# Two transformer blocks with routed experts on one core: gate weights computed behind the first selection, round 0's weight slots handed back in halves, the next router's small loads issued last

## The chip, the cores and the metric

The kernel runs on one core of one Trainium2 chip. The metric is the device time of one execution in microseconds, of which the kernel before has three. A core has TensorE (PE, with its weight loads as PEld), VectorE (DVE), ScalarE (ACT), GpSimd (POOL) and SyncE (SP), which here only issues transfers, and 16 DMA engines that move data between HBM and SBUF.

## The reference

Two blocks of two layers each over 256 tokens of width 1024, all in float32. Block one has an RWKV-7 layer and a dilated attention layer, block two has two layers of mixed attention. Each of the four layers ends in a routed mixture of 32 experts (4 groups of 8; top-1 group, top-2 experts in it). The change touches only this part, which is, cut to what matters:

```python
def hier_moe(h, router_g, router_g_b, router_e, router_e_b, w_gate, w_up, w_down):
    xt = h.reshape(-1, d)                                   # 256 x 1024
    g_logits = (xt @ router_g + router_g_b)
    g_prob = jax.nn.softmax(g_logits, axis=-1)
    _, g_top = lax.top_k(g_logits, 1)
    p_group = jnp.take_along_axis(g_prob, g_top, axis=-1)
    e_logits = jnp.einsum('td,gde->tge', xt, router_e) + router_e_b
    e_sel = jnp.take_along_axis(e_logits, g_top[:, :, None], axis=1)[:, 0]
    top_v, top_i = lax.top_k(e_sel, TOP_K_INNER)            # 2 of 8
    top_w = jax.nn.softmax(top_v, axis=-1) * p_group
    inner = jnp.sum(jax.nn.one_hot(top_i, 8) * top_w[..., None], axis=1)
    gates = jax.nn.one_hot(g_top[:, 0], 4)[:, :, None] * inner[:, None, :]
    for gi in range(N_EXPERT_GROUPS):
        hid = silu(einsum('td,edf->tef', xt, w_gate[gi])) * einsum('td,edf->tef', xt, w_up[gi])
        hid = hid * gates[:, gi, :, None]
        out = out + einsum('tef,efd->td', hid, w_down[gi])
```

Each expert has three weight matrices of 1 MB, so one layer's experts are 96 transfers of 1 MB each.

## The kernel before, in words

**Phases.** The program is a row of blocks (`nc.Block`). Inside a block each engine runs its own stream; at its end all five engines meet at a barrier, and the next block starts when the last of them is there, SP included. A layer's mixture of experts is `to_features_phase` (normalise and transpose), `route_phase` (layers 0 and 1) or `gate_route_phase` (layers 2 and 3, where the same routing runs beside a projection of 48 matmuls), `experts_phase`, and in layers 0 and 1 `moe_sums_phase`.

**Routing.** `route_parts` holds the pieces. PE makes the logits (L1971), turns the features back into rows (`turn_rows`, L1978; ACT moves them with L2007), and later counts with ten small matmuls which place each token has at its expert (`ranks`, L1989). `start_sums` (L1997) puts the residual into the banks in which the layer's output is summed. `choose` is a chain of small operations on DVE, each waiting for the one before: it selects the group and the two experts, computes the gate weights (L2065 to L2084), waits for the ranks, and makes from them the tables `key`, `gate`, `spare`, `count` and `over` (L2086 to L2115) that the experts' phase reads. `keep_awake` is a run of matmuls on the identity whose result nobody reads (L758).

**Experts.** They run in 11 rounds (`ROUNDS`), three experts to a round, plus one place lent to an expert with too many tokens. In a round PE gathers the tokens (`take_tokens`, L2324), multiplies them by the gate and up matrices (`first_layer`, L2366, 64 matmul records), turns the hidden values, multiplies by the down matrices (`second_layer`, L2384) and scatters the result (L2396). DVE builds the selecting matrices (`build`, L2501 and L2503) and moves tokens and results.

**Weights.** `plan_streams` writes out the order of all transfers of the kernel as units of up to 1 MB. `make_core` gives each unit one of 24 slots of 8 KB per partition; `k.freed` says for each unit which semaphore and count hands its slot back. `issue` (L361) walks the plan on SP: it waits for the slot to be free and issues the transfer, in order. `ahead` goes on past the current phase as far as the slots allow, so the end of an experts' phase issues the first units of the next weights. A round's gate and up slots are handed back together after the last matmul of its `first_layer`, its down slots after `second_layer`.

**Small loads.** `load_router` (L1918) loads the weights and biases of the next layer's router: 10 small transfers ahead of a layer of block one, 4 ahead of a layer of block two. They are issued first in `experts_phase`, ahead of `ahead`. After its transfers SP reads the overflow count from SBUF (`overflow`), and its part of the block ends.

Of the kernel before, what the change touches and what calls it, by code (L numbers as in the profile page):

```python
# [8 lines left out]

# [22 lines left out]
FIRSTS, SECONDS = 7, 6  # L32
RING = 2048
# [185 lines left out]
def make_core(nc, ctx, a):  # L219
# [27 lines left out]
    def sem(name):  # L247
# [3 lines left out]
    k.used, k.used_second = sem("units_used"), sem("second_layers_used")  # L251
    k.vec_chain = Chain(sem("vector_chain"))
# [29 lines left out]
    (k.route_logits, k.route_turned, k.route_ranks, k.route_steps, k.route_exp, k.route_rows, k.route_constants,  # L282
     k.embed_turned, k.embed_ready, k.gates_ready, k.sums_seeded) = (
        Signal(sem(name)) for name in (
            "route_logits", "route_turned", "route_ranks", "route_steps", "route_exponents", "route_rows", "route_constants",
            "embed_turned", "embed_ready", "gates_ready", "sums_seeded"))
# [14 lines left out]
    k.slots, k.last, k.rounds, ring = [], [-1] * BESIDE.stop, [0] * BESIDE.stop, range(SLOTS)  # L301
    k.at, k.freed, k.turn = {}, [], {}
    for name, units, *tags in plan_streams(a):
# [15 lines left out]
        def take(at, sem_, count):  # L319
            k.slots.append((at, k.last[at], k.rounds[at]))  # L320
            k.last[at] = len(k.slots) - 1
            k.rounds[at] += 1
            k.freed.append((sem_, count))

        if len(tags) == 2:
# [24 lines left out]
def issue(k, sp, upto):  # L350

    for n in range(k.issued, min(upto, len(k.plan))):
        src = k.plan[n]
        size = int(np.prod(src.shape[1:]))
        at, had, _ = k.slots[n]
        dst = k.store[:, at * SLOT:at * SLOT + size]
        if len(src.shape) == 3:
            dst = dst.rearrange("p (k n) -> p k n", k=src.shape[1])
        if had >= 0:
            sp.wait_ge(*k.freed[had])  # L360
# [22 lines left out]
def landed(k, pe, n):  # L383

    at, _, rounds = k.slots[n]
    pe.wait_ge(k.landed[at], 16 * (rounds + 1))
# [1534 lines left out]
def route_parts(k, i, logits_at, ranks_at):  # L1921
# [15 lines left out]
    k.xm = c.take(TILES * D).rearrange("p (t s m) -> p t s m", t=TILES, s=K8)  # L1937
    k.moe_end = c.at
    before, ones = (c.take(P) for _ in range(2))
    chosen, rank, gates, over = (v3(c.take(TILES * EX), TILES, EX) for _ in range(4))  # L1940
    peak = c.take(1)
    totals, limit, above, pick, order_ = (c.take(EX) for _ in range(5))
    slots_of, theirs = (v3(c.take(2 * EX), 2, EX) for _ in range(2))
    largest, spare = c.take(ROUNDS), v3(c.take(2 * ROUNDS), 2, ROUNDS)
# [1674 lines left out]
```

## Time and profile before

| | us |
|---|---|
| three runs: median (lowest to highest) | 2425.26 (2423.19 to 2428.99) |
| the profiled execution, its time | 2422.5 |
| its span in the trace | 2420.8 |
| PE busy in the span | 2212.5 (91%) |
| DVE busy | 876.8 (36%) |
| ACT busy | 404.7 (17%) |
| moved from HBM | 598.46 MB, 248 GB/s over the span |

The profiled execution is one run of its own, 2.8 us below the median of the three. All times in the rows further down are microseconds from the start of its span. The experts' phases begin at 507.6, 1125.0, 1650.2 and 2182.6.

### The profile page before, as it was taken

Reading aid. Unit: us, or ns where it says so; the run is one execution under the profiler, and the core shown is the slowest. Engines: PE = TensorE matmul, PEld = TensorE weight load, DVE = VectorE, ACT = ScalarE, POOL = GpSimd, SP = SyncE. Lnnn points to the kernel's source line nnn. Section 1 sums busy time; section 2 is a strip of 40 time slices with the busy share of each in tenths; the row PEclk is TensorE's granted clock in tenths of the full one; section 3 lists DMA queues with packets and bytes.
Section 4 is the critical chain, followed back from the end, with each engine's and each line's share of the span. In section 5 each row is a group of like instructions: output and inputs, shape, how many; then the busy total and the mean of one; then the engine's idle time right before and its main releaser. Section 6 shows DMA issues by size and latency. Waiting matters only on the chain. (4 is left out here: it accounts for less than half of the span.)

```text
span 2420.8 us, 38035 instructions
## 1 busy us (share of the span) xinstructions
PE 2212.5 (91%) x16241; PEld 1313.2 (54%) x16241; DVE 876.8 (36%) x1736; ACT 404.7 (17%) x729; POOL 22.1 (1%) x114
## 2 busy tenths in 40 slices
PE   5978998889988999998998899989998899899996
PEld 3748888564438668666443455445443455444442
DVE  5877886632114111324221262133111352132112
ACT  1023332010001000321000123121001224021001
POOL 0000000000000000000000000000000000000000
PEclk8989998799999999999999999999999899999998
DMA  9900000899996665126999633466999433567996
GB/s 377 357 1 3 3 3 23 334 365 420 420 418 238 220 225 192 70 80 277 421 421 419 209 122 122 184 256 266 422 421 412 140 124 120 195 275 301 421 421 250
DMA packets 139912, 602.05 MB, mean 249 GB/s; under 512 B 34840, under 2 KB 37976, under 8 KB 84960
## 3 DMA queue, kind: packets, MB, share of 16 engines
q1 hardware_dynamic: 126912, 591.66, 62.2%
q10 hardware_dynamic: 12576, 7.89, 1.2%
q8 instruction: 135, 2.21, 0.4%
q14 instruction: 33, 0.27, 0.0%
q0 software_dynamic: 256, 0.02, 0.0%
HBM read 598.46 MB, written 1.05 MB: 248 GB/s over the span
## 5 line engine op out<-in xcount | busy, mean ns | idle before, releaser
L2366 PE MATMUL ps<-store 128*32 128x512 f32 (+1 forms) x2816 | 322.9, 612 | 32.7 <-DMA store<-in_moe_w_up 17.4
L3125 PE MATMUL ps<-store,x_features 128*128 128x512 f32 x704 | 321.3, 600 | 4.8 <-PEq L2948 2.5
L416 PE MATMUL ps<-store 128*128 128x512 f32 x480 | 215.1, 609 | 10.9 <-PEq L767 7.9
L2366 PEld LDWEIGHTS ps<-store 128*32 128x32 f32 x2816 | 89.9, 112 | 235.1 <-issue 231.9
L3125 PEld LDWEIGHTS ps<-store,x_features 128*128 128x128 f32 x704 | 127.7, 191 | 136.6 <-issue 134.4
L2324 PEld LDWEIGHTS ps<-store 128*128 128x128 f32 x1408 | 162.9, 192 | 35.1 <-issue 24.7
L2324 PE MATMUL ps<-store 128*128 128x128 f32 x1408 | 165.7, 275 | 8.9 <-DVE store L2501 7.1
L448 PE MATMUL ps<-x_features,store 128*128 128x256 f32 x768 | 166.8, 379 | 0.9 <-PEq L767 0.9
L2384 PE MATMUL ps<-store 128*32 128x512 f32 (+1 forms) x1408 | 159.5, 593 | 4.2 <-issue 2.3
L416 PEld LDWEIGHTS ps<-store 128*128 128x128 f32 x480 | 93.1, 196 | 128.6 <-issue 128.5
L2396 PE MATMUL ps<-store 128*128 128x512 f32 x352 | 159.1, 594 | 0.0
L448 PEld LDWEIGHTS ps<-x_features,store 128*128 128x128 f32 x768 | 145.8, 190 | 22.9 <-issue 3.3
L2548 DVE TENSOR_TENSOR store<-ps,store 128x256 f32<-128x256 f32 x44 | 18.7, 425 | 348.4 <-ACT store L2466 348.4
L416 PE MATMUL ps<-store,x_features 128*128 128x512 f32 x320 | 144.7, 611 | 0.0
L2384 PEld LDWEIGHTS ps<-store 128*32 128x32 f32 x1408 | 44.0, 110 | 111.1 <-issue 110.8
L416 PEld LDWEIGHTS ps<-store,x_features 128*128 128x128 f32 x320 | 62.2, 196 | 77.5 <-issue 77.3
L2513 DVE COPY store<-ps 128x512 f32<-128x512 f32 x44 | 30.5, 692 | 198.3 <-PE ps L2324 198.0
L2396 PEld LDWEIGHTS ps<-store 128*128 128x128 f32 x352 | 63.3, 189 | 69.5 <-issue 67.9
L2466 ACT ACTIVATE store<-ps 128x256 f32<-128x256 f32 x44 | 16.9, 385 | 423.2 <-PE ps L2366 423.2
L2445 ACT ACTIVATE store<-ps 128x512 f32<-128x512 f32 x44 | 26.3, 597 | 318.5 <-PE ps L2324 318.5
L466 DVE SCALAR_TENSOR_TENSOR gate_rows<-store,condition,gate_rows 128x1024 f32<-128x1024 f32 x49 | 62.9, 1285 | 16.3 <-DMA store<-in_ada_w 11.9
L1339 PE MATMUL ps<-store 64*64 64x64 f32 x1536 | 56.3, 226 | 10.0 <-DVEq L1752 9.6
(431 smaller groups left out, 2319.7 us busy)
## 6 DMA issues: line engine op xcount, KB each, us to landing
store<-in_moe_w_gate SPq DMA_DIRECT2D x64, 1024.0 KB, 17.0
store<-in_moe_w_up SPq DMA_DIRECT2D x64, 1024.0 KB, 18.7
store<-in_moe_w_down SPq DMA_DIRECT2D x64, 1024.0 KB, 21.6
store<-in_w_exp_gate SPq DMA_DIRECT2D x64, 1024.0 KB, 14.9
store<-in_w_exp_up SPq DMA_DIRECT2D x64, 1024.0 KB, 16.9
store<-in_w_exp_down SPq DMA_DIRECT2D x64, 1024.0 KB, 18.2
store<-in_ada_w SPq DMA_DIRECT2D x48, 1024.0 KB, 13.9
store<-in_w_in SPq DMA_DIRECT2D x40, 1024.0 KB, 5.0
```

The source lines that it names most:

```text
L416: mm = pe.matmul(k.ps[:, set_ * 4 + tile * 2 + h, 0:n], xT[:, s, tile * P:(tile + 1) * P], w[:, kk, c0:c0 + n], start=(s == 0), stop=(s == ...
L448: mm = pe.matmul(k.ps[:, set_ * 4 + m // 2, (m % 2) * T:(m % 2 + 1) * T], w[:, kk, m * P:(m + 1) * P], xT[:, s, :], start=(s == 0 and m % ...
L466: link(vec.scalar_tensor_tensor(out=acc, in0=w[:, kk], scalar=k.cond[:, s:s + 1], in1=acc, op0=MUL, op1=ADD))
L1339: mm = pe.matmul(k.ps[half(cp), bank_, o * CH:(o + 1) * CH], lhsT(half(cp), o), rhs(half(cp), o), start=first and o == 0, stop=True, skip_ ...
L2324: mm = pe.matmul(k.ps[:, 4 + s // 4, (s % 4) * P:(s % 4 + 1) * P], k.xm[:, tile, s], slots[:, tile].rearrange("p w n -> p (w n)"), start=( ...
L2366: mm = pe.matmul(v3(k.ps[w * CAP:(w + 1) * CAP, 6, :], 2, F), xe[:, q % 2, s, w], both[:, :, s * F:(s + 1) * F], start=(s == 0), stop=(s = ...
L2384: mm = pe.matmul(k.ps[w * CAP:(w + 1) * CAP, 4 + h, :], hidT[:, q % 2, r, w * CAP:(w + 1) * CAP], both[:, r, h * HALF:(h + 1) * HALF], sta ...
L2396: pe.matmul(k.ps[:, 2 * tile + h, :], gatedT[:, q % 4, tile * P:(tile + 1) * P], out[:, h * HALF:(h + 1) * HALF], start=False, stop=True, ...
L2445: act.activation(xe[:, q % 2, 0:4].rearrange("p s w n -> p (s w n)"), k.ps[:, 4, :], ACT.Copy).then_inc(k.taken_act.sem, 1)
L2513: vec.tensor_copy(xe[:, q % 2, 4:8].rearrange("p s w n -> p (s w n)"), k.ps[:, 5, :]).then_inc(k.taken_vec.sem, 1)
L2548: vec.tensor_tensor(hid, k.ps[:, 6, F:2 * F], silu_out, MUL).then_inc(k.hidden_ready.sem, 1)
L3125: mm = pe.matmul(k.ps[:, 2 * (j % 2) + tile, :], x, row[:, 0:HALF], start=(s_ == 0), stop=(s_ == K8 - 1))
```

## The change

It has four parts.

1. In `choose`, the selection is followed at once by `chosen` and its signal to PE, and `key` is made straight from PSUM. What computes the gate weights (`weigh`), the lent slots (`lend`) and the overflow counts (`exceed`) is moved into the experts' phase: `weigh`, which calls `lend`, between the two operations of `build(0)`, `exceed` between `move_gated(0)` and `build(1)`. PE's value loads of the lent slots for round 0 stand ahead of the transposes `turn(-1)` and wait for `lend`; `turn(0)` waits for `exceed`.
2. In `route_phase`, PE runs `start_sums` ahead of `ranks` and not behind it, and `keep_awake` stands behind the ranks, with 11 matmuls for 14. ACT moves the rows ahead of its second exponent.
3. Round 0's six gate and up slots are handed back in two parts: the first four of the eight row blocks when PE has used them in all places, the rest as before. The six units that follow in these slots are loaded as 12 transfers of half the size, first halves ahead.
4. `load_router` is called behind `ahead`.

```diff
@@ make_core @@
-            k.freed.append((sem_, count))
+            k.freed.append([*parts, (sem_, count)])
...
-                    take(k.turn[layer][0][m % FIRSTS] + half, k.used, start + 2 * m + half + 1 - (early if m < 2 * (WIDE - 1) else 0))
+                    take(k.turn[layer][0][m % FIRSTS] + half, k.used, start + 2 * m + half + 1 - (early if m < 2 * (WIDE - 1) else 0),
+                         [(k.rows_used, (len(PARTS) - 1) * layer + p + 1) for p in range(len(PARTS) - 1)] if m < WIDE - 1 else ())
@@ issue @@
+        if in_parts(n):
+            if in_parts(n - 1):
+                continue
+            for p, (r0, r1) in enumerate(PARTS):
+                for m in itertools.takewhile(in_parts, itertools.count(n)):
+                    at, had, _ = k.slots[m]
+                    sp.wait_ge(*k.freed[had][p])
+                    sp.dma_start(k.store[:, at * SLOT + r0 * F:at * SLOT + r1 * F], k.plan[m][:, r0 * F:r1 * F]).then_inc(k.landed[at], 16)
+            continue
@@ route_parts: choose @@
         first_best(e2, m2, oh2, s8, PER_GROUP)
...
         link(vec.tensor_tensor(s8, oh1, oh2, ADD))
         for tile in range(TILES):
             link(vec.tensor_tensor(v3(chosen[:, tile, 0:EXPERTS], N_GROUPS, PER_GROUP), group[:, tile].to_broadcast([P, N_GROUPS, PER_GROUP]),
                                    s8[:, tile:tile + 1].to_broadcast([P, N_GROUPS, PER_GROUP]), MUL))
         vec.sem_inc(k.route_steps.sem, 1)
+        link(vec.tensor_tensor(ex, m2, m1, SUB))
+        vec.sem_inc(k.route_steps.sem, 1)
+        link(vec.tensor_scalar(far, chosen, -FAR, FAR, MUL, ADD))
+
+        key, spare_key = k.key[:, :, :, 1:WIDE], k.key[:, :, :, 0]
+        vec.wait_ge(k.route_ranks.sem, k.route_ranks.at(1))
+        link(vec.tensor_tensor(key, by_round(rank), by_round(far), ADD))
+        link(vec.scalar_tensor_tensor(out=above, in0=totals, scalar=float(WIDE), in1=order_, op0=MUL, op1=ADD))
...
+        link(vec.tensor_tensor(by_round(other), key, by_round(each(pick)), MUL))
+        link(vec.tensor_reduce(spare_key, by_round(other), X, ADD))
+        link(vec.tensor_scalar(spare_key, spare_key, float(CAP), None, SUB))
+
+    def weigh(vec):
+
+        link = lambda ins: k.vec_chain.link(vec, ins)
+        lend(vec)
+        vec.wait_ge(k.route_exp.sem, k.route_exp.at(2))
+        link(vec.tensor_reduce(pg, eg, X, ADD))
+        link(vec.scalar_tensor_tensor(out=w1, in0=ex, scalar=1.0, in1=pg, op0=ADD, op1=MUL))
+        link(vec.reciprocal(w1, w1))
@@ route_phase @@
             r.turn_rows(pe)
-            keep_awake(k, pe, 3, 14)
+            r.start_sums(pe)
             r.ranks(pe)
-            r.start_sums(pe)
+            keep_awake(k, pe, 6, 11)
@@ experts_phase @@
-            load_router(k, sp, i + 1)
             load_columns(k, sp, norm_columns(k, i))
             ahead(k, sp, n0 + 3 * EXPERTS)
+            load_router(k, sp, i + 1)
             overflow(sp, general)
...
+                    if q == 0 and s + 1 == PARTS[0][1]:
+                        mm.then_inc(k.rows_used, 1)
...
-            build(0)
+            build(0, r.weigh)
             take_tokens(0)
             move_gated(0)
+            r.exceed(vec)
             build(1)
```

SP at the start of layer 0's experts' phase, in the kernel before. `router` and `router_bias` are the next router's tiles, `store` holds the weight slots.

```order
L2273 UNCONDITIONAL_BRANCH [waits barrier_Pool_Activation_PE_DVE_SP_release]
L1918 DMA router<-in_moe_router_g 128x8x4
L1918 DMA router_bias<-in_moe_router_g_b 128x4
L1918 DMA router<-in_moe_router_e 128x8x8
L1918 DMA router_bias<-in_moe_router_e_b 128x8
...
L361 DMA store<-in_moe_w_gate 128x2048 [waits units_used]
```

The same place in the changed kernel, where `issue`'s halves are L372 and its whole units L379.

```order
L2310 UNCONDITIONAL_BRANCH [waits barrier_Pool_Activation_PE_DVE_SP_release]
L372 DMA store<-in_moe_w_gate 128x1024 [waits first_rows_used]
L372 DMA store<-in_moe_w_up 128x1024 [waits first_rows_used]
...
L372 DMA store<-in_moe_w_gate 128x1024 [waits units_used]
L372 DMA store<-in_moe_w_up 128x1024 [waits units_used]
```

The small loads are gone from the start, and the first six units come in two waits. SP at the end of the same phase, before: the last units of the next weights, then the read of the overflow count (L2267).

```order
L361 DMA store<-in_at_w_qkv 128x2x1024 [waits second_layers_used]
L361 DMA store<-in_ada_w 128x2x1024 [waits second_layers_used]
L361 DMA store<-in_at_w_qkv 128x2x1024 [waits second_layers_used] x2
L2267 TENSOR_LOAD store
L2267 ISA x2
```

And the same place in the changed kernel.

```order
L379 DMA store<-in_at_w_qkv 128x2x1024 [waits second_layers_used]
L379 DMA store<-in_ada_w 128x2x1024 [waits second_layers_used]
L379 DMA store<-in_at_w_qkv 128x2x1024 [waits second_layers_used] x2
L1936 DMA router<-in_moe_router_g 128x8x4
L1936 DMA router_bias<-in_moe_router_g_b 128x4
L1936 DMA router<-in_moe_router_e 128x8x8
L1936 DMA router_bias<-in_moe_router_e_b 128x8
...
L2304 TENSOR_LOAD store
L2304 ISA x2
```

The ten small loads (two pairs of them shown, the second pair comes four times) now stand between the last unit and the read of the count.

PE in layer 0's `route_phase`, before, from the turned rows (L1978) to the barrier.

```order
L1978 MATMUL ps<-identity,x_features 128x128 x16
L758 MATMUL ps<-identity 128x128 x14
L1989 MATMUL ps<-store 128x33 [waits route_rows,route_constants,route_steps]
L1989 MATMUL ps<-store 128x33 x4
L1997 MATMUL ps<-x_tokens,identity 128x512 [waits route_steps]
L1997 MATMUL ps<-x_tokens,identity 128x512 x3
L2134 UNCONDITIONAL_BRANCH
```

And in the changed kernel, with the turned rows as L2005, the sums' start as L2024, the ranks as L2016 and `keep_awake` as L776.

```order
L2005 MATMUL ps<-identity,x_features 128x128 x16
L2024 MATMUL ps<-x_tokens,identity 128x512 [waits route_steps]
L2024 MATMUL ps<-x_tokens,identity 128x512 x3
L2016 MATMUL ps<-store 128x33 [waits route_rows,route_constants,route_steps]
L2016 MATMUL ps<-store 128x33 x4
L776 MATMUL ps<-identity 128x128 x11
L2172 UNCONDITIONAL_BRANCH
```

The start of the sums has taken the place of `keep_awake`, and nothing but `keep_awake` stands behind the ranks.

## Rows read from the trace of the kernel before

**Rows 1.** The page: busy time of PE, share of the span, instructions.

```profile
PE 2212.5 (91%) x16241; PEld 1313.2 (54%) x16241; DVE 876.8 (36%) x1736; ACT 404.7 (17%) x729; POOL 22.1 (1%) x114
```

**Rows 2.** PE's timeline, layer 0: start, duration, what; idle before in brackets.

```profile
662.42 9.49 PE L2366 MATMUL ps<-store 128*32 x64 [5.15 <-DMA store<-in_moe_w_up]
...
684.78 7.07 PE L2366 MATMUL ps<-store 128*32 x64 [1.77 <-DMA store<-in_moe_w_up]
...
702.17 7.07 PE L2366 MATMUL ps<-store 128*32 x64 [2.21 <-DMA store<-in_moe_w_up]
```

**Rows 3.** Windows: length, busy time by engine, PE clock, DMA share, GB/s.

```profile
600.00:660.00 60.00, 57.27 (x447) 28.59 (x445) 12.54 (x25) 3.54 (x7) 0.00 (x0) 1.00 1.01 420
...
1131.00:1137.00 6.00, 6.00 (x60) 1.75 (x52) 0.18 (x1) 0.00 (x0) 0.00 (x0) 1.00 0.02 4
```

**Rows 4.** PE's timeline, layer 0's routing up to the first `first_layer`.

```profile
496.46 3.39 PE L758 MATMUL ps<-identity 128*128 128x128 f32 x28
500.17 1.27 PE L1989 MATMUL ps<-store 128*128 128x33 f32 x10 [0.32 <-ACT store L2007]
502.12 3.70 PE L1997 MATMUL ps<-x_tokens,identity 128*128 128x512 f32 x8 [0.68 <-DVEq L2088]
...
512.87 7.07 PE L2366 MATMUL ps<-store 128*32 x64 [0.72 <-issue]
```

**Rows 5.** DVE's timeline, layer 0: the selection's end, the chain's end, `build(0)`.

```profile
497.60 0.17 DVE L2041 TENSOR_TENSOR store<-store 128x16 f32<-128x16 f32 x1
...
506.86 0.23 DVE L2115 TENSOR_TENSOR store<-store 128x64 f32<-128x64 f32 x1
507.61 0.43 DVE L2501 TENSOR_TENSOR store<-places,store 128x256 f32<-128x256 f32 x1 [0.52 <-PEq L2134]
```

**Rows 6.** SP's timeline, layer 0's small loads and the first unit after them.

```profile
510.58 4.20 SPq L1918 DMA_DIRECT2D router_bias<-in_moe_router_e_b  x1
514.82 0.55 SPq L1918 DMA_DIRECT2D router<-in_moe_router_e  x1
...
518.00 0.66 SPq L1918 DMA_DIRECT2D router_bias<-in_moe_router_e_b  x1
520.00 0.33 SPq L361 DMA_DIRECT2D store<-in_moe_w_gate  x1
```

**Rows 7.** The timeline at the end of layer 0's experts' phase.

```profile
723.80 4.71 SPq L361 DMA_DIRECT2D store<-in_at_w_qkv  x2
724.19 0.27 PE L2433 MATMUL ps<-identity 128*128 128x128 f32 x1
730.15 1.02 ACT L2592 ACTIVATE x_tokens<-ps 128x1024 f32<-128x1024 f32 x1 [20.46 <-PEq L2272]
```

**Rows 8.** DMA issues between 726.19 and 727: KB, us from issue to landing.

```profile
store<-in_at_w_qkv SPq DMA_DIRECT2D x1, 1024.0 KB, 18.7
```

**Rows 9.** The end of layer 1's experts' phase: last unit, its landing, PE, ACT.

```profile
1333.57 0.91 SPq L361 DMA_DIRECT2D store<-in_w_in  x1
...
store<-in_w_in SPq DMA_DIRECT2D x1, 1024.0 KB, 14.4
...
1342.23 0.27 PE L2433 MATMUL ps<-identity 128*128 128x128 f32 x1
1343.01 1.02 ACT L2592 ACTIVATE x_tokens<-ps 128x1024 f32<-128x1024 f32 x1 [14.68 <-PEq L2272]
```

**Rows 10.** The same of layer 2.

```profile
1864.27 2.53 SPq L361 DMA_DIRECT2D store<-in_w_in  x1
...
1871.50 0.27 PE L2433 MATMUL ps<-identity 128*128 128x128 f32 x1
1872.26 0.35 ACTq L2963 DMA_DIRECT2D gate_rows<-in_ln_g  x1
```

**Rows 11.** Layer 2 after its first rounds, PE and then SP.

```profile
1682.66 7.13 PE L416 MATMUL ps<-store,x_features 128*128 128x512 f32 x16
...
1689.83 1.85 SPq L361 DMA_DIRECT2D store<-in_w_exp_down  x4
```

More of the change, by code:

```diff
@@ L10 @@
+import itertools
 import math
@@ L32 @@
 FIRSTS, SECONDS = 7, 6
+PARTS = ((0, 4), (4, 8))
 RING = 2048
@@ L300, in make_core @@
     k.plan, k.starts, k.stops, n = [], {}, [], 0
-    k.slots, k.last, k.rounds, ring = [], [-1] * BESIDE.stop, [0] * BESIDE.stop, range(SLOTS)
+    k.slots, k.last, k.landings, ring = [], [-1] * BESIDE.stop, [0] * BESIDE.stop, range(SLOTS)
     k.at, k.freed, k.turn = {}, [], {}
@@ L317, in make_core, with take @@
         assert n % 2 == 0, "gate and up projections take neighbouring slots"
-        def take(at, sem_, count):
-            k.slots.append((at, k.last[at], k.rounds[at]))
+        def take(at, sem_, count, parts=()):
+            had = k.last[at]
+            k.landings[at] += len(k.freed[had]) if had >= 0 else 1
+            k.slots.append((at, had, k.landings[at]))
             k.last[at] = len(k.slots) - 1
-            k.rounds[at] += 1
-            k.freed.append((sem_, count))
+            k.freed.append([*parts, (sem_, count)])
         if len(tags) == 2:
@@ L350, in issue, with in_parts @@
 def issue(k, sp, upto):
+    def in_parts(n):
+        return n < min(upto, len(k.plan)) and k.slots[n][1] >= 0 and len(k.freed[k.slots[n][1]]) > 1
     for n in range(k.issued, min(upto, len(k.plan))):
@@ L383, in landed @@
 def landed(k, pe, n):
-    at, _, rounds = k.slots[n]
-    pe.wait_ge(k.landed[at], 16 * (rounds + 1))
+    at, _, landings = k.slots[n]
+    pe.wait_ge(k.landed[at], 16 * landings)
 def used_up(k, eng, n):
@@ L1937, in route_parts @@
     k.xm = c.take(TILES * D).rearrange("p (t s m) -> p t s m", t=TILES, s=K8)
+    k.out = c.take(D)
+    o = Carver(k.out, D)
+    gates, over = (v3(o.take(TILES * EX), TILES, EX) for _ in range(2))
+    peak = o.take(1)
+    limit, pick = (o.take(EX) for _ in range(2))
+    slots_of, theirs = (v3(o.take(2 * EX), 2, EX) for _ in range(2))
+    spare = v3(o.take(2 * ROUNDS), 2, ROUNDS)
+    ohg, eg = (v3(o.take(TILES * N_GROUPS), TILES, N_GROUPS) for _ in range(2))
+    oh1, oh2 = (v3(o.take(TILES * PER_GROUP), TILES, PER_GROUP) for _ in range(2))
+    cols = v3(o.take(8 * TILES), 8, TILES)
     k.moe_end = c.at
     before, ones = (c.take(P) for _ in range(2))
[L1940 to L1944, printed above, removed]
+    chosen, far = (v3(c.take(TILES * EX), TILES, EX) for _ in range(2))
+    above, order_ = (c.take(EX) for _ in range(2))
+    largest = c.take(ROUNDS)
     other = v3(c.take(TILES * EX), TILES, EX)
@@ L1988, in ranks @@
             for m, (w, tile) in enumerate(terms):
-                mm_ = pe.matmul(k.ps[:, ranks_at, n * EX:(n + 1) * EX], w, chosen[:, tile], start=(m == 0),
+                mm_ = pe.matmul(k.ps[:, 7, n * EX:(n + 1) * EX], w, chosen[:, tile], start=(m == 0),
                                 stop=(m == len(terms) - 1))
```

108 lines of the change are left out of this document (55 added, 53 removed).

## The prediction

> **What bounds the kernel now.** I read the page, then the experts' phases in PE's timeline, then windows with the DMA's share, then the timeline at the start and the end of each experts' phase. PE is busy for 91% of the span [rows 1], so the page alone says that PE is the bound. The experts' phases say more. From the first hand-back of slots on, the DMA engines are full at 420 GB/s [rows 3], and in the last rounds PE waits for gate and up matrices: 5.15, 1.77 and 2.21 us in layer 0 [rows 2]. So the end of such a phase is set by when the stream of 1 MB units starts again, as far as nothing later holds it. Ahead of that start the DMA engines have next to nothing: in layer 1 their share is 0.02 from 1131 to 1137 [rows 3]. The chain that leads to the start is the routing on DVE, then `build(0)`, then `first_layer(0)` [rows 4, 5].
>
> A second bound stands at the end of the phase. In layer 0 PE's last matmul ends at 724.46, and the next block begins only at 730.15 [rows 7]. DVE, ACT and GpSimd have nothing to do in these 5.7 us; SP is still issuing the next layer's units until 723.80 + 4.71 = 728.51, and from there to the next block it is 1.6 us (its read of the count and the barrier). One such issue takes over 2 us where an issue with an empty queue takes 0.33 [rows 6]: SP is held until the queue has room. The queue is then 18.7 us deep [rows 8]. So in layer 0 the block ends when SP does, and in layers 1 and 2 SP has its last unit away at 1334.5 and 1866.8, 7 to 8 us and 5 us before PE ends at 1342.5 and 1871.8 [rows 9, 10].
>
> **The change, part by part.**
>
> *Routing, layers 0 and 1.* Before, DVE ends the selection at 497.77 and the whole chain at 507.09, and `build(0)` starts 0.52 later, at 507.61 [rows 5]. After, three more operations (0.7 us by the spacing of 0.2 in [rows 5]) make `chosen`, at 498.5. PE now runs `start_sums` first: 3.70 us [rows 4], from the end of the turned rows, where `keep_awake` now starts, 496.5, to 500.2. Then the ranks, 1.27 us, to 501.5. DVE does seven operations on up to 66 columns, at some 0.26 each 1.8 us, to 503.5. PE's new `keep_awake` has 22 records for 28, 22/28 x 3.39 = 2.7 us [rows 4], to 504.1, and is last. With 0.5 for the barrier `build(0)` starts at 504.6, 3.0 us earlier. The 15 operations of `weigh` and `lend` come to 3.5 us between the halves of `build(0)`; PE gathers tokens meanwhile, and the transposes wait 0.1 us for them. That leaves S = 2.9 us, and I take the same for layer 1. If the barrier does not wait for `keep_awake`, S is 3.5; if PE ran the start of the sums at half its rate (7.4 us), S would be -0.8.
>
> *Routing, layers 2 and 3.* PE's projection ends last, its instructions are the same, S = 0, and the moved operations cost the 0.1.
>
> *Halves.* The first hand-back comes at half of `first_layer(0)`'s 7.07 us [rows 4], 3.5 earlier. The 12 transfers of 0.5 MB carry shorter rows; I allow 0.3 us for them. In layers 0 and 1 the stream stays full from there on, since the next hand-back comes while six units of 2.5 us are on their way, so all of it counts: the stream is earlier by D = 2.9 + 3.5 - 0.3 = 6.1 us. PE's waits for weights, 9.1 us in [rows 2] alone, are more than the 3.2 by which this exceeds S, so the end of the experts' work is earlier by D too. In layer 2 it does not count: SP has all slots filled by 1676, and then waits for the slots that the projection L416 hands back, until 1689.83 [rows 11]. An earlier start only makes that pause longer. The same in layer 3. What covers these 3.5 us is PE's projection, whose time nothing here changes.
>
> *Small loads.* At the start of the phase they cost nothing in the kernel before: in layer 1 the DMA share is already down to 0.02 [rows 3] when the first hand-back comes. In layer 0 they end at 518.66 [rows 6], just before 520.00; left there, they would have held up the halves, so the move makes the halves possible. At the end they are behind a full queue. How SP stands there is in [rows 6]: the first bias load after a `moe_router_e` load took 4.20 us, because the load before it, 1024 short pieces, could not be put into the queue while two units of weights and the first small loads were in it. It returned at 514.78, when these were through; after that the remaining six loads took 518.66 - 514.82 = 3.84 us. I take this for the end: SP returns from the same load when the last unit is through, about 0.3 us before its landing is signalled.
>
> Layer 0: last landing 726.20 + 18.7 = 744.9 [rows 7, 8], less D, less 0.3, is 738.5. Plus 3.9 for the other six, plus 1.6 to the next block: 744.0, against 730.15. That is 13.8 us later.
> Layer 1 has four small loads, and the second pair ends the waiting: 1333.57 + 14.4 = 1348.0 [rows 9], less 6.1, less 0.3, plus 1.6 is 1343.2, against 1343.01: 0.2 later, all of D gone.
> Layer 2: 1864.27 + 14.4 = 1878.7 (by layer 1's depth), less 0.3, plus 1.6 is 1880.0, against 1872.26 [rows 10]: 7.7 later. Layer 3 has no next router: 0.1.
>
> The sum is 13.8 + 0.2 + 7.7 + 0.1 = 21.8 us. A late block passes on in full, as I take it: what follows is a projection on PE whose first weights have all landed by then. The profiled execution took 2422.5, which becomes 2444.3; it lies 2.8 below the median of the three runs, so the median becomes 2447. I forecast 2446.
>
> The disputed price is SP's wait at a full queue. Below: if each small load costs SP only its own 0.55 to 0.66 us, layer 0's ten take 6.1 us, which is D, and the block ends as before; layer 1 keeps its 6.1; layer 2's SP ends at 1869.2 and still hides behind PE. The sum, with the 0.2 of layers 2 and 3, is -5.9 us. Above: D may be as small as 2.4, with the S of -0.8, in two layers, 7.4 more; I allow 2 more for a slow start of PE after a long idle time. That is 9. I take the price of [rows 6], as it is the same loads behind the same kind of units.
>
> The Trainium skill, "DMA: Bandwidth & Descriptors", section "Issuing engines are not separate DMA queues", says that the time a sequencer takes to start a transfer is usually small beside the transfer. [Rows 6] differ: 4.20 us of SP for a load of 4 KB. By that section the sum would be the -5.9.
>
> **The rivals.**
>
> *No wait at the queue.* The mechanism above as its lower bound: small loads are taken at once. For it: eight of the ten in [rows 6] took under 0.7 us. Against: those were issued with the queue nearly empty or first in their row, and the units in [rows 7] show SP held by a queue 18.7 us deep. 2422.5 - 5.9 = 2416.6, as a median 2419: faster. It decides from where a wait at the queue comes to less than about 4 us at each end: layer 0 pays it in full, layer 1 hides 4.5 of it behind PE and layer 2 some 1.5, against the 6.1 gained in layer 1. 0.14. The section of the Trainium skill named above would make this the case.
>
> *Half the wait.* SP returns when half of what is queued is through, and the rest goes at 0.6 each. Layer 0: 728.5 - 6.1 + 18.7/2 + 8 x 0.6 + 1.6 = 738.2, 8.0 later. Layer 1: 1334.5 - 6.1 + 7.2 + 1.2 + 1.6 = 1338.4, 4.6 earlier. Layer 2: 1866.8 + 7.2 + 1.2 + 1.6 = 1876.8, 4.5 later. With 0.1 of layer 3 +8.0, a median of 2433. For it: the first of the long loads was taken with units still ahead of it. Against: the second was not. 0.12.
>
> *SP does not hold the block.* The 5.7 us after 724.46 would have another cause, and both D's come through: -12.0, a median of 2413. Nothing else is running there. 0.04.
>
> *More than forecast.* As forecast, with the additions named above: 2453 to 2456. 0.08.
>
> *The forecast,* 2438 to 2453: 0.62.
>
> **How the numbers follow.** The time is the likeliest case's. The range 2428 to 2456 holds it, half the wait and part of the more: about 0.8. A change under 0.2% (4.9 us) is about what these runs cannot tell from none. Faster holds the first and third rival but for the part of the first that ends near the bound: 0.15. Within: 0.05. Slower, the rest: 0.80.
>
> **What would show it.** In the changed kernel's timeline of SP, one bias load of 10 us and more at the end of layer 0's experts' phase, and PE idle ahead of the next block's `keep_awake` for some 25 us, not 7.5. In layers 1 and 2 one long bias load each, with the next block 1.6 us behind SP. At the start, `first_layer(0)` near 510.0 in layer 0, SP's first half near 513.6, PE's last `first_layer` some 6 us earlier, no earlier one in layers 2 and 3. If the bias loads are short, I am wrong with the sign; if `first_layer(0)` is not earlier, I am wrong with S.

## The result and the profile after

The changed kernel takes 2452.86 us (median of 4 runs, 2448.31 to 2456.02), the kernel before beside it 2426.85 (2423.19 to 2428.99). The ratio is 1.0111, 95% interval 1.0090 to 1.0132: slower by 1.1%, some 27 us, where the forecast said 2446 and +21.8. The profiled execution of the changed kernel took 2448.31 us, the fastest of its four (span 2446.5, before 2420.8).

PE's busy time did not change; its share fell because the span grew (compare [rows 1]). Part 1 of the page of the changed kernel:

```profile
PE 2210.8 (90%) x16229; PEld 1313.4 (54%) x16229; DVE 873.6 (36%) x1720; ACT 404.7 (17%) x729; POOL 22.1 (1%) x114
```

The place that decides is the end of layer 0's experts' phase. SP's timeline of the changed kernel, with the first operation of the next block on ACT behind it; [rows 7] answer to it:

```profile
718.77 4.74 SPq L379 DMA_DIRECT2D store<-in_at_w_qkv  x2
723.55 2.51 SPq L1936 DMA_DIRECT2D router<-in_moe_router_g  x1
726.10 9.55 SPq L1936 DMA_DIRECT2D router_bias<-in_moe_router_g_b  x1
...
736.37 2.89 SPq L1936 DMA_DIRECT2D router_bias<-in_moe_router_e_b  x1
...
742.49 0.71 SPq L1936 DMA_DIRECT2D router_bias<-in_moe_router_e_b  x1
744.52 1.02 ACT L2644 ACTIVATE x_tokens<-ps 128x1024 f32<-128x1024 f32 x1 [38.60 <-PEq L2309]
```

The last unit of weights has left SP 3.4 us after PE's end; then ten small loads take 19.7 us, one of them 9.55. The next block starts at 744.52, 14.4 us later than before. PE's timeline at the same place shows what waits:

```profile
719.83 0.27 PE L2481 MATMUL ps<-identity 128*128 128x128 f32 x1
746.30 7.34 PE L776 MATMUL ps<-identity 128*128 128x128 f32 x38 [26.20 <-PEq L2637]
```

The same matmuls in the kernel before:

```profile
731.92 6.23 PE L758 MATMUL ps<-identity 128*128 128x128 f32 x38 [7.47 <-PEq L2585]
```

PE stands idle for 26.2 us, where it was 7.47. The 38 matmuls are 1.1 us slower now, and one would put that down to the long pause; the section on why shows that no run supports this. A window of the changed kernel over these matmuls (length, busy times, PE clock, DMA share, GB/s):

```profile
746.00:754.00 8.00, 7.70 (x43) 7.74 (x44) 4.22 (x8) 1.49 (x2) 0.00 (x0) 0.61 0.00 0
```

At the block's start the granted clock averages 0.61, so PE works there mostly at the lower of its two levels (1.2 of 2.4 GHz). In the stream's full stretch of [rows 3] nothing has changed: 421 GB/s for 420.

Layers 1 and 2 show the same picture with four small loads. SP and ACT at the end of layer 1's phase, then at the end of layer 2's ([rows 9, 10]):

```profile
1342.92 4.29 SPq L379 DMA_DIRECT2D store<-in_w_in  x2
1347.25 4.86 SPq L1936 DMA_DIRECT2D router<-in_w_route_group  x1
1352.15 5.21 SPq L1936 DMA_DIRECT2D router_bias<-in_b_route_group  x1
...
1357.99 2.47 SPq L1936 DMA_DIRECT2D router_bias<-in_b_route_expert  x1
1361.54 1.02 ACT L2644 ACTIVATE x_tokens<-ps 128x1024 f32<-128x1024 f32 x1 [22.80 <-PEq L2309]
...
1886.73 2.64 SPq L1936 DMA_DIRECT2D router<-in_w_route_group  x1
1889.41 5.13 SPq L1936 DMA_DIRECT2D router_bias<-in_b_route_group  x1
...
1895.18 2.73 SPq L1936 DMA_DIRECT2D router_bias<-in_b_route_expert  x1
1899.32 0.35 ACTq L3015 DMA_DIRECT2D gate_rows<-in_ln_g  x1
```

PE's last matmul ends at 1353.49 and 1891.47, 8 us before each next block. In neither layer did PE wait for SP in the kernel before.

The start of the phase is where the gain was to come from. PE's timeline of the changed kernel in layer 0 ([rows 4]), and DVE's `build(0)` and the last operation ahead of it ([rows 5]):

```profile
496.32 3.60 PE L2024 MATMUL ps<-x_tokens,identity 128*128 128x512 f32 x8
499.76 1.20 PE L2016 MATMUL ps<-store 128*128 128x33 f32 x10
500.79 2.70 PE L776 MATMUL ps<-identity 128*128 128x128 f32 x22
...
502.70 0.19 DVE L2108 TENSOR_SCALAR store<-store 128x22 f32<-128x22 f32 x1
503.79 0.42 DVE L2549 TENSOR_TENSOR store<-places,store 128x256 f32<-128x256 f32 x1 [0.90 <-PEq L2172]
```

DVE is done at 502.89, PE's `keep_awake` at 503.49, and `build(0)` starts 0.3 behind it. The first `first_layer` comes at 509.05 instead of 512.87, SP's first half at 512.74 instead of 520.00, and PE's last matmul ends 4.4 us earlier. PE still waits three times for a gate or up matrix:

```profile
656.25 8.77 PE L2410 MATMUL ps<-store 128*32 x64 [2.80 <-DMA store<-in_moe_w_up]
679.26 7.07 PE L2410 MATMUL ps<-store 128*32 x64 [3.14 <-DMA store<-in_moe_w_up]
696.70 8.77 PE L2410 MATMUL ps<-store 128*32 x64 [2.27 <-DMA store<-in_moe_w_up]
```

The ledger of the profiled executions, each stretch against the same stretch before (us):

| stretch | forecast | measured |
| --- | --- | --- |
| start to layer 0's next block | +13.8 | +14.4 |
| to layer 1's logits (attention) | 0 | +2.0 |
| layer 1's logits to its next block | +0.2 | +2.1 |
| to layer 2's logits | 0 | +1.4 |
| layer 2's logits to its next block | +7.7 | +7.1 |
| to layer 3's logits | 0 | -2.2 |
| layer 3 | +0.1 | +0.9 |
| sum | +21.8 | +25.7 |

### The profile page after: what moved, and what is told of

Its sections match the earlier page's. It is cut to its first block and busy times, and to the rows that moved or that the text cites. A ratio compares the mean times of both kernels' runs of the same rounds, so it can differ in the third digit from the quotient of the medians.

```text
span 2446.5 us, 38027 instructions
## 1 busy us (share of the span) xinstructions
PE 2210.8 (90%) x16229; PEld 1313.4 (54%) x16229; DVE 873.6 (36%) x1720; ACT 404.7 (17%) x729; POOL 22.1 (1%) x114
## 5 line engine op out<-in xcount | busy, mean ns | idle before, releaser
L2361 PEld LDWEIGHTS ps<-store 128*128 128x128 f32 x1408 | 163.0, 192 | 30.9 <-issue 24.7
## 6 DMA issues: line engine op xcount, KB each, us to landing
store<-in_ada_w SPq DMA_DIRECT2D x48, 1024.0 KB, 13.8
```

The costliest lines, as they stand in the source:

```text
L2361: mm = pe.matmul(k.ps[:, 4 + s // 4, (s % 4) * P:(s % 4 + 1) * P], k.xm[:, tile, s], slots[:, tile].rearrange("p w n -> p (w n)"), start=( ...
```

## The experiments

The theory had two halves: SP is held at its full queue by the small loads, and the block by SP; and an earlier stream start ends the experts earlier. Each ratio below is against the kernel before on the same chip.

**Who issues the small loads.** ScalarE has little work in this phase, so it got them first, once in the changed kernel and once in the kernel before; and the kernel before got the move alone.

```diff
-            load_router(k, sp, i + 1)            # SP, behind the expert weights
+                if q == 2:                       # ScalarE, in its loop over the rounds
+                    load_router(k, act, i + 1)
```

> The changed kernel with one edit: the next router's small loads are issued by ScalarE, in round 2 of the experts, and no longer by SyncE behind the expert weights. Theory (SyncE is held at its full queue by these loads, and the block by SyncE): all that the late blocks cost goes, and what the routing and the halves gained stays. Layer 0's next block begins 1.6 us after SyncE's last unit, near 724 (before 730.15, changed 744.52); layer 1's is some 5 us ahead of before relative to its logits; layer 2's as before. In sum -10 to -12 us against before, 2413 to 2417. Rival (the block ends are late for another reason, the next layer's units or TensorE): above 2440, as in the changed kernel. Second rival (ScalarE's loads are held by the same full DMA queues and hold ScalarE): ScalarE shows an issue of 10 us or more, and the rounds of the experts stretch.

Measured: 2449.17 us (6 runs) against 2423.36, ratio 1.0106 (1.0084 to 1.0127). The second rival came true. ScalarE's timeline in layer 0:

```profile
566.53 20.81 ACTq L1936 DMA_DIRECT2D router_bias<-in_moe_router_e_b  x1
...
589.62 13.28 ACTq L1936 DMA_DIRECT2D router_bias<-in_moe_router_e_b  x1
...
607.38 0.38 ACT L2513 ACTIVATE store<-ps 128x256 f32<-128x256 f32 x1 [42.16 <-issue]
```

A 4 KB load held ScalarE for 20.81 us, and the silu that all wait for came after an idle time of 42 us. The experts ended at 745.79, where the changed kernel had 720.10 (its logits were 3.4 earlier). So another engine's queue is no way around the wait: ScalarE is held too, and there somebody waits.

> The kernel before with one edit: the next router's small loads are issued by ScalarE in round 2. Theory: at the start of the experts' phase they cost the kernel before nothing, so 2425 +- 3, the same as before within 0.2%, and the first hand-back of slots in layer 0 is still at 520.00. Rival (they do cost SyncE time at the start): 2 us or more faster in each of layers 0 and 1, 2420 or less.

Measured: 2461.73 us, 1.0149 (1.0118 to 1.0179). Neither side was right: the same wait (21.02 us at one load, 42.7 us ahead of the silu) makes the kernel before 36 us slower. What the small loads cost at the start of the phase is told by before_quiet below.

> The kernel before with one edit: the next router's small loads stand behind the expert weights in SyncE's order, as in the changed kernel; halves and routing as before. Theory: it pays the wait at a full queue without the gains. Layer 0's next block 744.9 + 3.9 + 1.6 - 0.3 = 750.1, 20 us later than 730.15; layer 1 about 6 later (1348.0 - 0.3 + 1.6 = 1349.3 against 1343.01), layer 2 about 7.7 later; in sum +32 to +34, of which the changed kernel showed 2 us given back in layer 3: 2456 to 2461. Rival (the loads only cost their own 0.6 us each): +2 to +6, below 2433.

Measured: 2461.92 us, 1.0152 (1.0122 to 1.0181), 0.9 us above the theory's range and far from the rival's. In layer 0 one bias load takes 9.54 us and the next block begins at 751.42; its logits were 1.27 late, so that is 20.0 later, as reckoned. In layers 1 and 2 the stretch from the logits to the next block grew by 7.2 and 6.7, where 6 and 7.7 were expected.

**Which of the loads holds SP.** In two kernels half of the small loads stay on SP behind the weights, and GpSimd, which has no work in this phase, issues the other half.

```diff
-            load_router(k, sp, i + 1)
+            load_router(k, sp, i + 1, slice(1, None, 2))    # bias_behind: biases; weights_behind: slice(0, None, 2)
+        @block.gpsimd
+        def _(pool):
+            load_router(k, pool, i + 1, slice(0, None, 2), k.router_pool[(i + 1) % (2 * DEPTH)])
```

> The changed kernel with the router's weight loads (1024 short pieces each, 512 to 1024 for the others) issued by GpSimd and only its bias loads (128 pieces each) left on SyncE behind the expert weights. Theory (what holds SyncE is room in the queue, which long loads use up): the biases cost 0.7 to 2.4 us each, no 9.55 us issue; SyncE ends some 8 us after its last unit's issue in layer 0, near 730, and the next block there begins near 731 to 732, not 744.5; total near 2425 or less. Rival (any small load is held until the units ahead are through): one issue of 9 us or more again and a next block near 742.

> The other half: the five or two weight loads stay on SyncE behind the expert weights, the bias loads go to GpSimd. Theory (room in the queue): the first weight load takes 2.5 us as now and the second one takes the 9 to 10 us that the first bias load took; SyncE ends at about 740 in layer 0 and the next block begins near 741.5; total near 2440. Rival (the bias loads, broadcasts of one row to 128 partitions, are what is slow): no issue above 3 us, next block near 728, total near 2420.

Measured, one run each: 2417.96 us with the biases behind, 2442.84 with the weights. SP in layer 0, first with the biases behind, then with the weights behind; the row after that is the group by line, with the shortest, median and longest of the four loads in ns:

```profile
726.33 2.51 SPq L1938 DMA_DIRECT2D router_bias<-in_moe_router_g_b  x1
728.88 3.96 SPq L1938 DMA_DIRECT2D router_bias<-in_moe_router_e_b  x4
```

```profile
726.91 2.53 SPq L1938 DMA_DIRECT2D router<-in_moe_router_g  x1
729.48 14.52 SPq L1938 DMA_DIRECT2D router<-in_moe_router_e  x4
```

```profile
L1938 SPq DMA_DIRECT2D router<-in_moe_router_e x4: 665/2084/9542, 729.5 to 743.3; - x4
```

The issue of 9.5 us has nothing to do with biases as such, as far as these two profiles show: with the weight loads alone one of them takes 9.54 us, as the bias load did that stood behind the first weight load. Five bias loads of 128 pieces each take 6.5 us together, five weight loads of 1024 pieces 17.1. The weight loads are also eight times as large; that bytes alone do not set the wait is told by the 1 MB units just ahead of them, two of which go in 4.74 us. With the weights behind, the next block of layer 0 begins at 745.88, with the biases behind at 734.48. (I had put them at 741.5 and at 731 to 732. With the weights, the three loads behind the long one took another 5.0 us; with the biases, SP's last unit was 2.8 us later than in the changed kernel.) In layer 1 the biases no longer hold the block at all: PE ends at 1339.34, ACT starts at 1339.84.

**Where else they can stand.**

loads_first puts them back where the kernel before has them:

```diff
+            load_router(k, sp, i + 1)
             load_columns(k, sp, norm_columns(k, i))
             ahead(k, sp, n0 + 3 * EXPERTS)
-            load_router(k, sp, i + 1)
```

loads_mid, further down, puts them ahead of the phase's 41st unit:

```diff
             load_columns(k, sp, norm_columns(k, i))
+            issue(k, sp, n0 + 40)
+            load_router(k, sp, i + 1)
             ahead(k, sp, n0 + 3 * EXPERTS)
-            load_router(k, sp, i + 1)
```

> The changed kernel with one edit: the small loads are ahead of the expert weights again, as in the kernel before; halves and routing as changed. Theory: in layer 0 they are held until the two units ahead of them are through (514.78 in the kernel before) and end near 518.6, so the halves start 6 us late and layer 0 keeps only 1 of its 6 us; layer 1 keeps its 4 to 5; layer 2 and 3 as before; no late block. -5 to -6 us, near 2420. Rival (the move was needed for nothing): the halves start by 513.6 in layer 0 too, and the sum is -10 to -12, near 2414.

Measured: 2420.74 us (10 runs), 0.9993 (0.9977 to 1.0008): the interval holds both no gain and the 5 us that I gave. The profiled run's span is 5.6 under that of before. The first half leaves SP at 520.22, where the theory had it. Layer 1 gained 5.0 us from the routing and 1.9 from the stream. Layer 0 lost 2 us instead of gaining one: the experts took 215.7 us from the first `first_layer` on, 211.6 before.

> The changed kernel with one edit: GpSimd, which has no work in the experts' phase, issues the next router's small loads at the start of that phase, on its own queue and semaphore. ScalarE and SyncE were both held by these loads (ScalarE for 20.8 and 13.3 us at one load). Theory (a load is held at full DMA engines whichever engine issues it, and costs the kernel only what that engine holds up): nothing waits for GpSimd, so halves and routing come through in layer 0 (next block near 724 against 730.15), layer 1 (5.3 us as with the loads ahead) and nothing is lost in layer 2. -10 to -12 us against before, 2412 to 2416. Rival (the loads' short pieces slow the stream itself): the stream is later by 3 us or more in each layer, 2420 or above. Second rival (GpSimd's loads are starved and the next router waits for them): a pause ahead of the next logits.

Measured: 2423.52 us (10 runs), 0.9993 (0.9982 to 1.0004). No block end is held by the small loads (the next block starts 6.2 us behind PE's end in layer 0, 5.7 before, and 0.5 in layers 1 and 2), and yet no gain shows. The first rival holds in layer 0. GpSimd's loads left between 507.46 and 542.82, and the stream was slower while they ran. Windows of this kernel and of the changed one:

```profile
525.00:545.00 20.00, 18.52 (x168) 10.71 (x164) 4.86 (x11) 1.58 (x3) 3.21 (x5) 1.00 1.02 371
```

```profile
525.00:545.00 20.00, 18.52 (x168) 10.68 (x164) 4.61 (x9) 1.58 (x3) 0.00 (x0) 1.00 1.01 413
```

The DMA engines are full in both, but move 371 and 413 GB/s: 0.84 MB less in 20 us, 2 us of the stream. The stream began 3.4 us later here; in the window that lies as far behind its own start, 521.57 to 541.57, the changed kernel moves 401, and the loss is 1.5 us. In layer 0 the experts took 214.1 us from the first `first_layer` on, 211.1 in the changed kernel, the 3 us of the rival; in layer 1 it was 211.3 against 210.1, and there 4.0 us of the gain are left. The profiled run loses them again in stretches between the experts' phases, which vary in this way in kernels that are the same there (see the section on why).

> The changed kernel with SyncE's small loads in the middle of the expert weights: ahead of the phase's 41st unit of 96, and not behind all of them. Theory (SyncE is held until most of what is ahead of it is through): one long bias load of 10 us or more as at the end, and since SyncE issues nothing meanwhile the DMA engines run nearly dry: the stream loses what the remaining small loads take, 3 to 4 us in layer 0 and 0.6 to 3 in layers 1 and 2; the end of the experts' work is later than in the changed kernel by up to that where TensorE waits for weights, but no block end is held by more than before: 2420 to 2428. Rival (only the end of the block is slow at small loads, for instance because two streams of weights meet there): no long issue in mid-stream and 2412 to 2416.

Measured, one run: 2425.14. The place is right and my price for it was too low. SP in layer 0, and the window over it:

```profile
553.18 0.56 SPq L1936 DMA_DIRECT2D router<-in_moe_router_g  x1
553.79 9.76 SPq L1936 DMA_DIRECT2D router_bias<-in_moe_router_g_b  x1
...
570.52 0.90 SPq L379 DMA_DIRECT2D store<-in_moe_w_down  x2
...
550.00:571.00 21.00, 21.00 (x169) 9.50 (x162) 4.72 (x10) 0.98 (x2) 0.00 (x0) 1.00 0.81 289
```

289 GB/s instead of 420 for 21 us is 2.75 MB, 6.5 us of the stream and not 3 to 4. From the first `first_layer` on the experts took 219.3 us, 8.2 more than in the changed kernel, and 213.6 in layer 1, 3.4 more. The next block starts 7.1 us behind PE's end in layer 0 (5.7 in the kernel before) and 0.5 in layers 1 and 2.

**In quiet stretches, and what the parts are worth.** SP issues the loads for layer 1 in the dilated attention, those for layers 2 and 3 ahead of the branch projections.

```diff
-            load_router(k, sp, i + 1)                        # in experts_phase
+        @block.sync                                          # in dilated_phase, which had no SP program
+        def _(sp):
+            load_router(k, sp, 1)
...
+            load_router(k, sp, DEPTH + int(names[0][-1]))    # in two_products_phase, ahead of its units
             ahead(k, sp, end)
```

> The changed kernel with one edit: SyncE issues the small loads far from the experts, where the DMA engines have little to do: layer 1's router during the dilated attention (DMA share 0.00 to 0.04 from 1000 to 1060 in the kernel before), those of layers 2 and 3 ahead of the first branch projection (share 0.35). Theory (two costs of the small loads: the issuer held at a full queue, and the stream slowed by their short pieces wherever it is full): neither is left. Layer 0: TensorE's last matmul near 720.5, next block 1.6 us behind SyncE's last unit, near 725 (5 us ahead of before); layer 1: 5 us ahead, layer 2 none. In sum -9 to -11 us, 2412 to 2416. Rival (the block ends are still held, or the attention pays for the loads): 2420 or above.

Measured: 2418.08 us (12 runs) against 2422.82, 0.9969 (0.9955 to 0.9984): faster. The first load leaves at 1000.79 and the last at 1006.60, none over 0.68 us, and no run shows them to cost the attention anything: with them in the kernel before (before_quiet) it is 375.4 us from layer 0's next block to layer 1's logits, as without them, and here 377.5, as in the changed kernel without them. The gain of 3.9 to 10.9 us reaches what I gave only at its upper end. Layer 0's next block is the miss: 731.01, and from the logits on 2.4 us earlier than before, not 5.

> As the kernel with the loads in the quiet stretches, with the homes of round 0 handed back whole (one part, no signal at the middle of the first layer). Theory: the first transfer starts 3.5 us later in every layer; in layers 0 and 1 the end of the experts' work is later by 3.2 us or a little less, in layers 2 and 3 it is not: +5 to +6.4 us against that kernel, near 2419 to 2421. Rival (the halves are worth nothing, TensorE's pauses take the time up): +-1 us.

```diff
-PARTS = ((0, 4), (4, 8))
+PARTS = ((0, 8),)
...
-                    if q == 0 and s + 1 == PARTS[0][1]:
-                        mm.then_inc(k.rows_used, 1)
```

Measured: 2418.42 us (10 runs), 0.9981 (0.9967 to 0.9995). Against the kernel with halves the medians differ by 0.3 us and the means by 0.5, with a 95% interval of 3.7 either way: that leaves out the +5, but not a gain of the halves of up to 4 us. The profiles say why it is small. SP's first row, then one row of issues with the time to landing for the sixth unit, of the kernel with whole homes:

```profile
514.23 0.33 SPq L379 DMA_DIRECT2D store<-in_moe_w_gate  x1
...
store<-in_moe_w_up SPq DMA_DIRECT2D x1, 1024.0 KB, 16.3
```

The sixth unit left at 516.69 and landed 16.3 later, 18.8 us after the first issue. With halves, SP in the kernel with the quiet loads, and the last half's landing:

```profile
516.26 0.33 SPq L372 DMA_DIRECT2D store<-in_moe_w_gate  x1
...
524.19 0.45 SPq L372 DMA_DIRECT2D store<-in_moe_w_up  x1
...
store<-in_moe_w_up SPq DMA_DIRECT2D x1, 512.0 KB, 13.7
```

524.19 + 13.7 - 516.26 = 21.6 us for the same 6 MB. Windows of 12 us from 6 us behind the first issue, whole and halves:

```profile
520.20:532.20 12.00, 11.41 (x108) 6.23 (x104) 2.54 (x6) 0.98 (x2) 0.00 (x0) 1.00 1.01 425
```

```profile
522.30:534.30 12.00, 11.52 (x104) 6.32 (x104) 2.54 (x6) 0.98 (x2) 0.00 (x0) 1.00 1.01 383
```

> The kernel before (routing and whole homes as before) with the small loads in the quiet stretches. Against the kernel with whole homes and the new routing it tells what the routing gives: theory 2.9 us in each of layers 0 and 1, so this kernel is 5 to 6 us slower than that one, 2424 to 2427, the same as before within 0.2%. Rival (the small loads at the phase's start cost the kernel before something in layer 0): 1 to 3 us faster than before.

Measured: 2424.48 us (10 runs), 1.0006 (0.9991 to 1.0021), the same as before. Against it the kernel with whole homes is about 6 us faster (the means differ by 6.5, with a 95% interval of 3.4 either way), as the theory had it: the routing. In the profiles the stretch from the logits to the first `first_layer` is 24.8 us in layers 0 and 1 here, 23.3 and 24.7 in the kernel before, 19.7 in both layers of the kernel with whole homes.

> As the kernel with the loads in the quiet stretches, and at the end of layer 0's experts' phase SyncE leaves the last two units of the next projection to the next block, so that it is free before TensorE ends. Theory (the block waits for SyncE at its full queue, 4.7 us for these two issues): the next block in layer 0 begins about 1 us behind TensorE's end, 3 us earlier than without this, and TensorE's projection there does not wait for the two late units, since some 15 us of transfers are still queued: -3 us against that kernel, 2409 to 2413. Rival (the projection is bound by the stream, not by its start): no gain, TensorE waits for weights in the projection instead.

```diff
-            ahead(k, sp, n0 + 3 * EXPERTS)
+            ahead(k, sp, n0 + 3 * EXPERTS, short=2 if i == 0 else 0)   # ends in issue(k, sp, max(end, upto - short))
```

Measured: 2411.75 us (9 runs), 0.9943 (0.9924 to 0.9963), the fastest of all, 14 us or so under the kernel before. The end of layer 0's phase with and without the two late units:

```profile
716.18 5.36 SPq L379 DMA_DIRECT2D store<-in_ada_w  x1
...
721.52 0.27 PE L2480 MATMUL ps<-identity 128*128 128x128 f32 x1
723.22 1.02 ACT L2643 ACTIVATE x_tokens<-ps 128x1024 f32<-128x1024 f32 x1 [16.18 <-PEq L2309]
...
724.94 1.38 SPq L379 DMA_DIRECT2D store<-in_at_w_qkv  x2
```

```profile
723.78 0.27 PE L2480 MATMUL ps<-identity 128*128 128x128 f32 x1
723.80 5.54 SPq L379 DMA_DIRECT2D store<-in_at_w_qkv  x2
731.01 1.02 ACT L2643 ACTIVATE x_tokens<-ps 128x1024 f32<-128x1024 f32 x1 [21.77 <-PEq L2309]
```

The block now starts 1.4 us behind PE's end instead of 7.0, and PE waits for no weights in the projection: up to 900 us its only waits are 3.2 and 0.9 us at block starts. That is 5.5 us, where I had given 3. It also shows that SP held the block: with nothing else changed, the 5.5 us behind PE's end are gone once SP is free.

## Why the prediction was right, and where it was not

*The queue at the block's end* was right, in place and size. The next block of layer 0 was forecast for 744.0 and came at 744.52; layer 2 +7.7, measured +7.1. The steps of the sum hold too. SP was to come back from the first `moe_router_e_b` load 0.3 us ahead of the last unit's landing, at 738.5, and to need 3.9 us for the other six. It came back at 739.26 (736.37 + 2.89); the last unit, issued at 721.2, landed 18.3 us later, at 739.4 to 739.5; the other six took 3.9. Only the long wait stood elsewhere, at the group's bias two loads earlier, 9.55 us where "10 us and more" was said. The move alone in the kernel before gave 20.0 in layer 0, as the same sum does without the gains. The rivals "no wait" and "half the wait" are out, and so is "SP does not hold the block", by quiet_short. For the Trainium skill, "DMA: Bandwidth & Descriptors", section "Issuing engines are not separate DMA queues", two things follow. That the DMAs of several engines run on the same 16 DMA engines agrees with the 20.81 us of ScalarE behind SP's units. That the time to start a transfer is usually small beside it does not hold for a small load at a full queue: SP was held for 9.55 us by a load that landed 12.4 us after its issue began.

*The routing* gives more than forecast. From the logits to the first `first_layer` it is 3.6 us less in layer 0 and 3.3 in layer 1, where S was 2.9: the barrier behind `keep_awake` took 0.3 and not 0.5, and each link ended some tenths early. The clock moves this stretch in steps: over the kernels shown here it is 19.7 to 19.9 or 21.4 to 21.6 us with the new order, 23.3, 24.6 to 24.8 or 26.0 with the old. In layer 1 PE makes the logits in 4.84 us in the changed kernel and in 3.73 in the one with whole homes, and the ten us around them have a granted clock of 0.72 and 0.85.

*The halves* are the step that failed: the sum took them as 3.5 us earlier, with 0.3 us allowed for the shorter rows, so 3.2 in each of layers 0 and 1. The first transfer does leave 3.5 us earlier. But twelve transfers with rows half as long take 20.0 us in the changed kernel (last half at 519.76 + 13.0, from 512.74) and 21.6 in the one above, whole ones 18.8: the price is 1.2 to 2.8 and not 0.3. From the first `first_layer` to PE's end, four kernels with whole homes need 211.4 to 211.6 us in layer 0 (before, before_quiet, quiet_whole, before_behind), the changed kernel 211.1, its two quiet variants 211.5 and 210.2: 0 to 1.4 us. In layer 1 the same four need 212.2, 212.2, 212.2 and 211.2, against 210.1, 209.8 and 211.5: up to 2.4 us, and once none. Part of the price is the rate: in the windows of 12 us above the halves move 383 GB/s, 380 in the changed kernel, and whole units 425, which makes 1.2 to 1.3 us of the stream. Another part may be no price of the halves: a prefetched unit was still landing when they began (until 514.8 in the changed kernel, until 518.3 in the one above), while with whole homes the last had landed at 512.8, ahead of the first transfer at 514.23. That was not tested.

So D, forecast as 6.1 in both layers, came out as 4.1 (layer 0) and 5.4 (layer 1) at PE's end. The block's end does not go by PE but by the last unit's landing. Counted from the logits, that came 5.2 us earlier than before in layer 0, and since the step from SP's last load to the next block took 1.3 us and not 1.6, the sum came out close. In layer 1 it came only 3.7 earlier (issued at 1346.3, landed at 1360.7; SP's last small load ended at 1360.46), 2.4 later than reckoned; less the 0.5 by which the step to the next block was shorter than 1.6, that is the 1.9 us that the sum missed there. Why the stream's end gained less than PE's did in layer 1 stayed open.

*"A late block passes on in full"* looks short by 2.0 us behind layer 0 and 1.4 behind layer 1, and too high by 2.2 behind layer 2. No run shows that the late block made any of it. From layer 0's next block to layer 1's logits the kernels shown here fall into three groups: 373.5 to 373.6 us, 375.3 to 375.6, and 377.4 to 377.7. The changed kernel is in the last, and so is quiet_short, whose block starts 1.4 us behind PE's end; the kernel before is in the middle one, and so is before_behind, whose block is the latest of all. Behind layer 2 the groups are 278.3 to 278.8 (the changed kernel), 280.4 to 280.6 (before) and 283.1 to 283.2.

Of the 2.0 us, 1.1 is the slow start of PE, which I had put under "more than forecast" as the price of a long idle time. The size was right and the reason was not. In the kernels of this study the same 38 matmuls took 7.37 us after an idle time of 3.20 (quiet_short), 5.89 after 14.56 (bias_behind) and 6.42 after 27.63 (before_behind):

```profile
724.99 7.37 PE L776 MATMUL ps<-identity 128*128 128x128 f32 x38 [3.20 <-PEq L2636]
```

```profile
753.19 6.42 PE L758 MATMUL ps<-identity 128*128 128x128 f32 x38 [27.63 <-PEq L2585]
```

So when the clock returns is not set by how long PE was idle, and this 1.1 us is no cost of the late block that any run shows; what sets it stayed open. The three groups go with it: the four kernels of 377.4 us and more took 7.3 to 7.4 us for these matmuls, the three of 373.6 us and less 5.9 to 6.1. The logits of layer 0 came between 486.8 and 492.8 in the kernels shown here, which are the same up to there. So of the measured +25.7, the stretches up to the three late blocks made 23.6, and the rest is no more than such differences between profiles.

*Layers 2 and 3* gained nothing, as forecast: the experts start as before and SP then waits for the projection. Layer 3's +0.9 is not the halves': before_quiet has it too.

## What to carry to other kernels

A DMA that is tiny in bytes is not free at a full queue. It has two prices: the engine that issues it stands still until there is room (up to 9.55 us for 2 KB on SP, 20.8 for 4 KB on ScalarE), and its short pieces take the DMA engines' time from the stream. Count its pieces before its bytes: the last units of 1 MB ahead of it took 2.3 to 2.5 us each. Pieces and bytes were not varied apart among the small loads. Moving such loads to the end of a phase, or to another engine, only chooses who waits; put them where the DMA engines are idle. And look at what ends a block: here the best gain, 5.5 us, was in leaving the last two prefetches to the next block.

Splitting a transfer to start it earlier pays only if the pieces cost less than the head start, and the head start counts only as far as the stream was really idle there.

## What was not expected of the hardware

ScalarE was held for 20.8 us by a load on its own queue while only SP's queue held large units, twice as long as SP was held by a bias load at its own queue (9.55 us). My reading, not tested, is that the other engine gets room more slowly while SP still adds units.

TensorE's slow start did not go with the length of the idle time before it: 7.37 us after 3.20, 6.42 after 27.63.

Full DMA engines (share 1.01 to 1.02) moved 420 GB/s in units of 1 MB in 128 rows, 383 while the rows were half as long, and 371 with GpSimd's small loads among them. The share alone does not show this; the GB/s beside it does.
